# Decay rows of a state-space scan spread by one product each, two small key projections in one job, table loads written ahead, in a two-block model on one core

## The chip, the core and the metric

The kernel runs on one core of a Trainium2 chip. The metric is the device time of one launch in microseconds (us), the median of several runs. PE is the matrix engine (TensorE), DVE the vector engine (VectorE), ACT the scalar engine (ScalarE), POOL the general engine (GpSimd), SP the engine that issues the transfers. The trace of one profiled execution gives every instruction a start, a duration and, where the engine stood idle before it, what ended that idle time.

## The reference, cut to what matters

256 positions of width 1024 go through two blocks. Every matrix product below is a projection with weights that come from main memory.

```python
h = rms_norm(x, norm1_g); u = h @ w_in              # one wide projection, split into:
(dq, dk, dv, iq, ik, iw, nq, nkv, ng, sz, sxbc, sdt, mg) = jnp.split(u, offsets, axis=-1)
# dk: 64 columns, the key of the first attention; ik: 32 columns, the key of its index scores
y_a = dsa_mixer(dq, dk, dv, iq, ik, iw)             # index scores, top 64 keys, softmax
y_b = nsa_mixer(nq, nkv, ng)                        # compressed, selected and window attention
y_c = ssd_mixer(sz, sxbc, sdt)                      # the scan
x = x + mix(y_a, y_b, y_c, mg) @ w_out;  x = x + relu(rms_norm(x) @ w_ff1)**2 @ w_ff2
x = x + even_mixer(rmsnorm(x));  x = x + odd_mixer(rmsnorm(x));  out = rmsnorm(x)

# in nsa_mixer: keys and values, 32 positions at a time, through one matrix each
# in ssd_mixer (32 heads, chunks of 128 positions):
a_cum = jnp.cumsum(dtc * a, axis=2)
seg = a_cum[:, :, :, None] - a_cum[:, :, None, :]
lmat = jnp.exp(jnp.where(tril, seg, -jnp.inf))      # a 128 x 128 matrix of decays for each head and chunk
y_diag = einsum(cb, lmat, dtc, xs)
```

## The kernel before, in words

All weights together are 286 units of 512 KB. SP streams them, one transfer for each, into a ring of five (`ring`). A projection runs at near single-precision accuracy from a rounded format (fp32r): each unit is split by ACT into a rounded part (`ring_hi`, L925, 128x1024) and then, by DVE or POOL, into the remainder (`ring_lo`, L583). A job on PE is 8 blocks of 128x128 weights; each block takes three products of 256 columns (L1850, L1851, L1852: high by high, high by low, low by high), so a job has 24, and its result lands in one of three PSUM slots (`p_proj`). A unit is split two jobs before PE needs it. `on_gpsimd` (L566) says which engine makes the remainder: always POOL in some phases; elsewhere by the number of the unit in the order of the splits, `hi_turn`: POOL where it is even, and in the phases xbc and gate where `hi_turn % 3 > 0`.

The order of all work is written out by hand in `schedule()`, a list of steps; each engine goes through the whole list and does its part of each step, so each engine's queue is in the order of that list, and engines wait for one another only by semaphores.

1. HEAD: eight jobs: iq (2), ik, dk, kc, vc, ks, kw. ik's 32 columns stand four times side by side in its block and dk's 64 columns twice. ACT takes each result out of PSUM (L1046 for ik, four copies of 32 partitions; L1050 for the others), after DVE has scaled it by the norm (L1196). Then the token projections, the eight dq jobs, and, after the first of them, `cmp_mm`: 32 products with 64 output columns and 30 moving columns, 16 for keys and then 16 for values (L1623).
2. From about 117 us the wide phases mg, xbc and sz, with groups of other work between jobs: 48 softmax groups (scores, DVE, ACT and POOL L698, transposes L1695, values L1713); then `prep` groups and 21 `quads` of the scan. In a quad, `uA` puts the cumulated decays of four heads into a score slot, for all 128 rows alike: four f32 products of 128 columns, each with one column of `dta` broadcast as the weights and the triangle `upper` as the moving side (L1753). In the following quad, `uE` takes that slot on ACT (L912, bias by head, L915, L918) and multiplies on POOL (L720, L724); `uB` (L1770, L1773) multiplies it with the values two quads at a time, DVE L1446 and L1451 finish y, and ACT splits y (L946).
3. br_dsa, br_nsa, br_ssd, w_out, ff1, ff2; the even mixer with a layer norm; the odd mixer; the last norm. Norms are a square root on ACT and a reciprocal on DVE. The square root sits in another function table of ACT than Exp, Tanh and the like, so a table load (ACT_TABLE_LOAD) stands right before the square root where the table in place is another one.

Of the kernel before, what the change touches and what calls it, by code (L numbers as in the profile page):

```python
# [11 lines left out]
P = 128  # L12
# [34 lines left out]
PHASES = [("iq", 2, 8), ("ik", 1, 8), ("dk", 1, 8), ("kc", 1, 8), ("vc", 1, 8), ("ks", 1, 8), ("kw", 1, 8),  # L47
# [14 lines left out]
LATE_TAG = {"iq": "h0u", "ik": "h0u", "dk": "h0u", "kc": "h0u", "vc": "h0u", "ks": "h0u", "kw": "h0u", "val_glu": "h2u"}  # L62
HEAD = [("job", "iq", 0), ("job", "iq", 1), ("job", "ik", 0), ("job", "dk", 0), ("job", "kc", 0), ("job", "vc", 0),
# [33 lines left out]
def schedule():  # L97
# [26 lines left out]
    for n, job in enumerate(HEAD):  # L124
# [11 lines left out]
    out += [("scale", HEAD[7])]  # L136
# [28 lines left out]
    prep = [[("btr",)], [("xtr", 0)], [("xtr", 1)], [("st", 0)], [("xtr", 2)], [("st", 1)], [("xtr", 3)],  # L165
# [3 lines left out]
    for i in range(16 + 5):  # L169
# [12 lines left out]
        quads.append(group)  # L182
    quads.append([("ynorm",)])
# [84 lines left out]
    out += even_yb[0:3] + [("lnm", 6), ("lnm", 7)] + [("lns", c) for c in range(8)] + [("lsq", c) for c in range(8)]  # L268
# [61 lines left out]
def psum_tenants(steps):  # L330
# [8 lines left out]
    for s in steps:  # L339
# [7 lines left out]
        elif k == "rgi":  # L347
# [25 lines left out]
def program(nc, x_t, w_stream, w_tok, w_cmp, w_rgi, cols, rows, out):  # L373
# [24 lines left out]
    with ExitStack() as ctx:  # L398
        def sb(name, shape):
            return ctx.enter_context(nc.sbuf_tensor(name, shape, F32))  # L400
# [22 lines left out]
        tok = sb("tok", [P, NT, TOK])  # L423
        sbuf_s = sb("sbuf_s", [P, 4, 512])
# [343 lines left out]
        def _(act):  # L768
# [27 lines left out]
            for s in steps:  # L796
# [5 lines left out]
                if k == "norm":  # L802
# [13 lines left out]
                elif k == "acum":  # L816
# [3 lines left out]
                    act.activation(dec[:, :], dec[:, :], ACT.Exp).then_inc(sem("dec_ready"), 1); note(sem("dec_ready"))  # L820
                elif k == "cmp_mm":
                    ps = take(s)
                    k_cmp, v_cmp = [ps[0:64, 256 * v:256 * v + 2 * N_CMP].rearrange("p (g n) -> p g n", g=2)
# [205 lines left out]
                elif k == "job" and s[1] not in ON_VECTOR:  # L1029
# [905 lines left out]
```

## Time and profile before

| | |
|---|---|
| median of 3 runs | 1080.53 us (1079.93 to 1082.53) |
| the profiled execution | 1083.67 us, span in the trace 1081.9 us |
| mean granted PE clock | 0.986 of full speed |
| PE busy | 1036.1 us, 96% of the span |
| DVE, ACT, POOL busy | 696.6, 610.3, 590.1 us |
| weight units | 286 of 512 KB; remainders: 178 on POOL, 98 on DVE |

A row of a timeline is: start, duration, engine, line, operation, output<-input, partitions x elements, count; in brackets the idle time of the engine before the row and what ended it. With a count over 1, the row stands for that many instructions one behind another, and its duration runs from the first start to the last end. PE's records overlap: an instruction's record is longer than its distance from the next one, so costs on PE are read from starts.

### The profile page before, as it was taken

Reading aid. Unit: us, or ns where it says so; the run is one execution under the profiler, and the core shown is the slowest. Engines: PE = TensorE matmul, PEld = TensorE weight load, DVE = VectorE, ACT = ScalarE, POOL = GpSimd, SP = SyncE. Lnnn points to the kernel's source line nnn. Section 1 sums busy time; section 2 is a strip of 40 time slices with the busy share of each in tenths; the row PEclk is TensorE's granted clock in tenths of the full one; section 3 lists DMA queues with packets and bytes.
Section 4 is the critical chain, followed back from the end, with each engine's and each line's share of the span. In section 5 each row is a group of like instructions: output and inputs, shape, how many; then the busy total and the mean of one; then the engine's idle time right before and its main releaser. Section 6 shows DMA issues by size and latency. Waiting matters only on the chain.

```text
span 1081.9 us, 21332 instructions
## 1 busy us (share of the span) xinstructions
PE 1036.1 (96%) x8145; PEld 983.5 (91%) x8145; DVE 696.6 (64%) x1467; ACT 610.3 (56%) x1229; POOL 590.1 (55%) x448
## 2 busy tenths in 40 slices
PE   8999999999999999989999999999999998999896
PEld 8799988998889989889989999999899987889896
DVE  7869576666663435784485553333799967787864
ACT  5455567776664467653456554444334446468853
POOL 3656345455544479634443443446678874466652
PEclk9999899999999999999999999999999999899998
DMA  8234333343224433234545555555444543534442
GB/s 313 97 119 152 100 116 108 109 137 118 99 98 137 156 118 118 79 112 160 177 156 183 188 176 187 183 181 174 156 172 157 176 155 117 196 136 141 147 163 77
DMA packets 43157, 158.08 MB, mean 146 GB/s; under 512 B 4912, under 2 KB 4912, under 8 KB 42672
## 3 DMA queue, kind: packets, MB, share of 16 engines
q1 hardware_dynamic: 42912, 156.69, 42.5%
q8 instruction: 65, 1.06, 0.4%
q14 instruction: 36, 0.29, 0.1%
q10 hardware_dynamic: 144, 0.03, 0.0%
HBM read 155.65 MB, written 1.05 MB: 145 GB/s over the span
## 4 chain that ended last, share of the span: by engine, by line
PE 74%; DVE 15%; ACT 5%; POOL 3%; issue 3%; DMA 1%; DVEq 0%; SPq 0%; ACTq 0%; POOLq 0%
PE p_proj L1850 20%; PE p_proj L1851 19%; PE p_proj L1852 19%; PE p_score L1685 3%; DVE arena_r L1189 3%; PE p_proj L1835 3%; DVE ring_lo L583 2%; PE p_pv L1713 2%; ACT ring_hi L925 2%; PE p_turn L1695 1%; POOL ring_lo L583 1%; DVE arena L1410 1%; PE p_score L1605 1%; PE p_score L1753 1%; DMA arena<-x_t 1%
## 5 line engine op out<-in xcount | busy, mean ns | idle before, releaser
L1850 PE MATMUL p_proj<-arena_r,ring_hi 128*128 128x256 f32 x2208 | 656.8, 297 | 23.4 <-POOL ring_lo L583 10.6
L1851 PE MATMUL p_proj<-arena_r,ring_hi 128*128 128x256 f32 x2208 | 628.5, 285 | 0.0
L1852 PE MATMUL p_proj<-arena_r,ring_lo 128*128 128x256 f32 x2208 | 628.3, 285 | 0.0
L583 POOL TENSOR_TENSOR ring_lo<-ring,ring_hi 128x1024 fp32r<-128x1024 f32 x178 | 428.2, 2408 | 305.9 <-ACT ring_hi L925 304.8
L1850 PEld LDWEIGHTS p_proj<-arena_r,ring_hi 128*128 128x128 f32 x2208 | 427.1, 193 | 41.1 <-issue 22.5
L1851 PEld LDWEIGHTS p_proj<-arena_r,ring_hi 128*128 128x128 f32 x2208 | 427.5, 194 | 7.5 <-issue 6.0
L1852 PEld LDWEIGHTS p_proj<-arena_r,ring_lo 128*128 128x128 f32 x2208 | 427.0, 193 | 0.0
L925 ACT ACTIVATE ring_hi<-ring 128x1024 fp32r<-128x1024 f32 x276 | 290.2, 1052 | 95.3 <-PE p_proj L1852 92.2
L583 DVE TENSOR_TENSOR ring_lo<-ring,ring_hi 128x1024 fp32r<-128x1024 f32 x98 | 127.1, 1297 | 74.3 <-ACT ring_hi L925 72.7
L698 POOL TENSOR_TENSOR sbuf_s<-sbuf_s,srow 128x256 f32<-128x256 f32 (+1 forms) x48 | 40.8, 850 | 76.0 <-DVE srow L1392 54.0
L948 ACT ACTIVATE arena_r<-arena 128x256 fp32r<-128x256 f32 x108 | 42.4, 409 | 39.8 <-DVE arena L1564 22.6
L591 POOL TENSOR_TENSOR arena_r<-arena,arena_r 128x256 fp32r<-128x256 f32 x59 | 46.3, 802 | 24.0 <-ACT arena_r L948 24.0
L946 ACT ACTIVATE arena_r<-arena,par 128x256 fp32r<-128x256 f32 x48 | 23.6, 503 | 62.5 <-DVE arena L1571 44.7
L1189 DVE SCALAR_TENSOR_TENSOR arena_r<-arena,par,arena_r 128x256 fp32r<-128x256 f32 x48 | 43.5, 907 | 10.3 <-ACT arena_r L946 8.6
L1571 DVE TENSOR_TENSOR arena<-arena,p_proj 128x256 f32<-128x256 f32 x40 | 16.8, 421 | 51.0 <-PE p_proj L1852 50.1
L1081 ACT ACTIVATE th<-p_proj 128x256 f32<-128x256 f32 x44 | 16.9, 384 | 56.5 <-PE p_proj L1852 56.4
L1380 DVE CUSTOM_DVE_ANT_0 sbuf_s<-p_score,caus,nrq 128x128 f32<-128x128 f32 (+1 forms) x64 | 24.2, 415 | 37.6 <-PE p_score L1685 37.3
L1484 DVE SCALAR_TENSOR_TENSOR p_score<-arena,par,p_score 128x256 f32<-128x256 f32 x116 | 47.0, 482 | 1.2
L870 ACT ACTIVATE sbuf_s<-sbuf_s,srow 128x128 f32<-128x128 f32 (+1 forms) x96 | 42.5, 448 | 2.7 <-DVE srow L1380 2.7
L1542 DVE SCALAR_TENSOR_TENSOR arena<-th,p_proj 128x256 f32<-128x256 f32 x44 | 18.5, 421 | 31.9 <-ACT th L1081 30.1
L1835 PE MATMUL p_proj<-arena,ring 128*128 128x256 f32 x160 | 36.5, 381 | 2.1 <-ACT p_proj L1069 1.1
L591 DVE TENSOR_TENSOR arena_r<-arena,arena_r 128x256 fp32r<-128x256 f32 x49 | 27.5, 561 | 17.0 <-ACT arena_r L948 15.3
(294 smaller groups left out, 1149.8 us busy)
## 6 DMA issues: line engine op xcount, KB each, us to landing
ring<-w_stream SPq DMA_DIRECT2D x286, 512.0 KB, 3.2
arena<-w_tok SPq DMA_DIRECT2D x1, 1632.0 KB, 13.0
arena<-w_rgi SPq DMA_DIRECT2D x1, 1536.0 KB, 6.5
arena<-x_t SPq DMA_DIRECT2D x4, 256.0 KB, 6.5
arena<-w_cmp SPq DMA_DIRECT2D x1, 1024.0 KB, 15.1
out_t<-arena SPq DMA_DIRECT2D x4, 256.0 KB, 2.6
par<-cols SPq DMA_DIRECT2D x1, 323.0 KB, 3.2
row<-rows ACTq DMA_DIRECT2D x1, 32.0 KB, 3.4
```

Source lines behind the costliest of these rows:

```text
L583: return eng.tensor_tensor(ring_lo[:, u % RING, :, :].rearrange("p k n -> p (k n)"), ring[:, u % RING, :, :].rearrange("p k n -> p (k n)") ...
L591: return eng.tensor_tensor(lo(c), src(c), hi(c).bitcast(F32), ALU.subtract)
L698: pool.tensor_tensor(p, p, r.unsqueeze(2).to_broadcast([P, 2, kl]), ALU.mult)\
L870: ins = act.activation(p, p, ACT.Exp, bias=srow[:, i % 4, 2 + h:3 + h], scale=-1.0, accum_out=srow[:, i % 4, 4 + h:5 + h])
L925: act.activation(ring_hi[:, hi_slot[u], :, :].rearrange("p k n -> p (k n)"), ring[:, u % RING, :, :].rearrange("p k n -> p (k n)"), ACT.Copy)\
L948: ins = act.activation(hi(c), src(c), ACT.Copy)
L1189: dve.scalar_tensor_tensor(out=lo(c), in0=src(c), scalar=col(GAIN[tag], c), in1=hi(c).bitcast(F32), op0=ALU.mult, op1=ALU.subtract)\
L1484: ins = dve.scalar_tensor_tensor(out=A(AC + cc) if tap == CONV_K - 1 else acc, in0=ub[:, cc, tap:tap + S], scalar=col("even_cw", CONV_K * ...
L1835: mm = pe.matmul(slot(s)[:, 0:S], ring[:, u % RING, b % 8, :], rhs[c], start=(c == 0), stop=(c == n - 1))
L1850: pe.matmul(slot(s)[:, 0:S], w_hi, hi, start=(c == 0), stop=False)
L1851: pe.matmul(slot(s)[:, 0:S], w_hi, lo, start=False, stop=False)
L1852: mm = pe.matmul(slot(s)[:, 0:S], w_lo, hi, start=False, stop=(c == n - 1))
```

## The change

- `ik` and `dk` become one job, `dkik`, whose block holds dk once and ik twice. ACT takes it out with six copies (two for dk, four for ik). HEAD has seven jobs, and there are 285 units. Since the units that follow have their number in the order of the splits lowered by one, `on_gpsimd` gives every second remainder to the other engine wherever it goes by that number.
- `cmp_mm` writes the values' result to partitions 64 to 127, and keys and values alternate.
- `uA` is one fp32r product of 512 columns: weights are a broadcast column of `pick` (two stacked pieces of the identity), the moving side is `arow`, which holds the cumulated decays of four heads in a row, for 16 groups, as rounded rows (partitions 0 to 15) and their remainders (32 to 47). A new step `arow`, in the first prep group, makes it: four products on PE, three copies on ACT, a clearing and a subtraction on DVE. `arow` lies where `tok` lay, so DVE's clearing waits until the last softmax product has read `tok` (`pv_done` at 48).
- `table` steps put the load of the square root's table earlier at four places: norms 3 and 4, the scan's norm, and the layer norm.

The diff, cut to its core:

```diff
-PHASES = [("iq", 2, 8), ("ik", 1, 8), ("dk", 1, 8), ("kc", 1, 8), ...
+PHASES = [("iq", 2, 8), ("dkik", 1, 8), ("kc", 1, 8), ...
+            if q >= 3 and c == 7:
+                out.append(("table", q))
             out.append(("nsq", q, c))
...
-        if n == 7:
+        if n == 6:
             out.append(("cmp_in", 0))
         if n >= 4:
-            out += [("split", "h0", 2 * n - 8), ("split", "h0", 2 * n - 7)]
+            out += [("split", "h0", c) for c in ((0, 1), (2, 3, 4), (5, 6, 7))[n - 4]]
...
-    prep = [[("btr",)], [("xtr", 0)], ...
+    prep = [[("btr",), ("arow",)], [("xtr", 0)], ...
+    quads[17].append(("table", "y"))
...
-    out += even_yb[0:3] + [("lnm", 6), ("lnm", 7)] + ...
+    out += even_yb[0:3] + [("table", "ln"), ("lnm", 6), ("lnm", 7)] + ...
...
+                if k == "table":
+                    act.preload_act_table(ACT.Sqrt)
...
+                elif k == "arow":                       # ACT
+                    ps = take(s)
+                    act.activation(pick[:, :], ident[:, 0:16], ACT.Copy)
+                    act.activation(pick[32:48, :], ident[32:48, 32:48], ACT.Copy)
+                    act.wait_ge(sem("arow_clear"), 1)
+                    act.activation(arow[0:16, :], ps[0:16, :], ACT.Copy)
...
+                elif k == "arow":                       # DVE
+                    dve.wait_ge(sem("pv_done"), 48)
+                    dve.memset(arow[:, :].bitcast(F32), 0.0)
+                    was_read(dve, s)
+                    dve.tensor_tensor(arow[32:48, :], slot(s)[0:16, :], arow[0:16, :].bitcast(F32), ALU.subtract)
...
-                    for v in range(2):                  # PE, cmp_mm
-                        for m in range(16):
-                            mm = pe.matmul(slot(s)[0:64, 256 * v:256 * v + 2 * N_CMP], wcmp[:, v, m, :],
+                    for m in range(16):
+                        for v in range(2):
+                            mm = pe.matmul(slot(s)[64 * v:64 * v + 64, 0:2 * N_CMP], wcmp[:, v, m, :],
...
+                elif k == "arow":                       # PE
+                    for h in range(4):
+                        mm = pe.matmul(slot(s)[0:16, P * h:P * h + P], dta[:, h:64:4], upper[:, :], start=True, stop=True)
...
-                    for h in range(4):                  # PE, uA
-                        n = 32 * t + 4 * hq + h
-                        mm = pe.matmul(slot(s)[:, P * h:P * h + P], dta[:, n:n + 1].to_broadcast([P, P]),
-                                       upper[:, :], start=True, stop=True)
+                    pe.matmul(slot(s), pick[:, i:i + 1].to_broadcast([P, P]), arow[:, :], start=True, stop=True)
...
-        "iq": tiles(iq), "ik": tiles(np.concatenate([ik] * 4, axis=1)), "dk": tiles(np.concatenate([dk, dk], axis=1)),
+        "iq": tiles(iq), "dkik": tiles(np.concatenate([dk, ik, ik], axis=1)),
```

Lines of the changed kernel stand some numbers later (L583 is L588 there, L1380 is L1409, L1388 is L1417, L1410 is L1439, L925 is L945, L991 is L1011, L996 is L1016). The rows below are an engine's instructions in the order of its program, without times.

On DVE, just ahead of the selection for the second half of the first attention's queries (L1410: the convolution of an xbc job; L583: a remainder; L1380: a softmax's numerators and their sum), the order before is:

```order
L1410 SCALAR_TENSOR_TENSOR arena<-p_proj,half,arena 128x253
L1410 SCALAR_TENSOR_TENSOR arena<-p_proj,half,arena 128x254
L1410 SCALAR_TENSOR_TENSOR arena<-p_proj,half,arena 128x255
L583 TENSOR_TENSOR ring_lo<-ring,ring_hi 128x1024
L1380 ISA sbuf_s,srow<-p_score,arena,nrq 128x128
L1380 ISA srow 128x1
```

And in the changed kernel, on the same engine and at the same place:

```order
L1439 SCALAR_TENSOR_TENSOR arena<-p_proj,half,arena 128x253
L1439 SCALAR_TENSOR_TENSOR arena<-p_proj,half,arena 128x254
L1439 SCALAR_TENSOR_TENSOR arena<-p_proj,half,arena 128x255
L1409 ISA sbuf_s,srow<-p_score,arena,nrq 128x128
L1409 ISA srow 128x1
```

The remainder has left DVE's queue here. In the whole stage of mg and xbc, 30 of the 36 remainders stand in POOL's queue, where 18 did.

On ACT, at the program's end (L991: the square of a column block for the last norm; L996: its gain; L804: the square root with its table), the order before is:

```order
L925 ACTIVATE ring_hi<-ring 128x1024
L991 ACTIVATE arena<-arena 128x256
L996 ACTIVATE arena<-arena,par 128x256
L804 ACT_TABLE_LOAD
L804 ACTIVATE root<-p_mean,small 128x256
```

And in the changed kernel, where L809 is the `table` step:

```order
L1016 ACTIVATE arena<-arena,par 128x256
L809 ACT_TABLE_LOAD
L1011 ACTIVATE arena<-arena 128x256
L1016 ACTIVATE arena<-arena,par 128x256
L812 ACTIVATE root<-p_mean,small 128x256
```

The load stood behind the last square and now stands ahead of it.

## Rows read from the trace of the kernel before

**Rows 1.** The page's busy times: us (share of the span) and instructions.
```profile
PE 1036.1 (96%) x8145; PEld 983.5 (91%) x8145; DVE 696.6 (64%) x1467; ACT 610.3 (56%) x1229; POOL 590.1 (55%) x448
```

**Rows 2.** PE's waits: us in total, times, longest us.
```profile
PE p_proj L1850 <- POOL ring_lo L583: 10.6, 12, 2.5
```

**Rows 3.** Timeline of PE in the head, in job dq 0 and at `cmp_mm`.
```profile
35.06 0.35 PE L1850 MATMUL p_proj<-arena_r,ring_hi 128*128 128x256 f32 x1 [0.47 <-POOL ring_lo L583]
...
49.94 0.28 PE L1851 MATMUL p_proj<-arena_r,ring_hi 128*128 128x256 f32 x1
...
52.58 0.28 PE L1852 MATMUL p_proj<-arena_r,ring_lo 128*128 128x256 f32 x1
52.79 3.92 PE L1623 MATMUL p_score<-arena 128*64 128x30 f32 x64
```

**Rows 4.** Timeline of PE around the first uA, and at the first uB.
```profile
383.30 1.05 PE L1753 MATMUL p_score<-upper,dta 128*128 128x128 f32 x8
384.11 0.36 PE L1850 MATMUL p_proj<-arena_r,ring_hi 128*128 128x256 f32 x1
...
399.32 1.09 PE L1770 MATMUL p_pv<-sbuf_s,arena 128*64 128x128 f32 x16
```

**Rows 5.** Timelines at the 14th uA: ACT, then PE.
```profile
439.02 0.51 ACT L946 ACTIVATE arena_r<-arena,par 128x256 fp32r<-128x256 f32 x1 [5.28 <-DVE arena L1451]
...
443.35 1.16 PE L1753 MATMUL p_score<-upper,dta 128*128 128x128 f32 x8 [1.83 <-ACT sbuf_t L915]
```

**Rows 6.** Windows: us, busy (count) of PE, PEld, DVE, ACT, POOL; granted clock, DMA.
```profile
390.60:437.60 47.00, 44.69 (x412) 42.50 (x411) 23.02 (x54) 35.53 (x86) 46.62 (x32) 1.00 0.34 113
152.00:298.00 146.00, 144.36 (x1148) 128.84 (x1149) 99.06 (x310) 101.36 (x275) 75.69 (x62) 1.00 0.32 109
487.40:490.80 3.40, 3.40 (x19) 3.40 (x18) 2.49 (x4) 0.00 (x0) 0.00 (x0) 0.50 0.02 6
920.90:927.70 6.80, 6.01 (x28) 6.04 (x29) 3.06 (x4) 1.76 (x3) 3.03 (x2) 0.50 0.71 284
```

**Rows 7.** Timeline at 146 to 154 us: DVE, then PE.
```profile
145.90 1.23 DVE L583 TENSOR_TENSOR ring_lo<-ring,ring_hi 128x1024 fp32r<-128x1024 f32 x1
...
150.89 1.10 PE L1685 MATMUL p_score<-kk_d,arena 128*128 128x512 f32 x2 [0.74 <-DVE arena L1332]
153.36 0.36 PE L1850 MATMUL p_proj<-arena_r,ring_hi 128*128 128x256 f32 x1 [1.37 <-issue]
```

**Rows 8.** Timeline of all engines at 482 to 487 us.
```profile
482.47 1.76 DVE L1457 RECIPROCAL p_mean<-root 128x256 f32<-128x256 f32 x1
...
483.00 2.37 POOL L583 TENSOR_TENSOR ring_lo<-ring,ring_hi 128x1024 fp32r<-128x1024 f32 x1 [2.81 <-ACT ring_hi L925]
...
484.26 2.20 DVE L583 TENSOR_TENSOR ring_lo<-ring,ring_hi 128x1024 fp32r<-128x1024 f32 x1
...
486.61 0.36 PE L1850 MATMUL p_proj<-arena_r,ring_hi 128*128 128x256 f32 x1 [1.97 <-DVE ring_lo L583]
```

**Rows 9.** Timelines at 912 to 922 us: POOL, then PE.
```profile
912.02 4.50 POOL L591 TENSOR_TENSOR arena_r<-arena,arena_r 128x256 fp32r<-128x256 f32 x5
919.20 2.35 POOL L583 TENSOR_TENSOR ring_lo<-ring,ring_hi 128x1024 fp32r<-128x1024 f32 x1 [2.68 <-ACT ring_hi L925]
...
921.69 0.55 PE L1850 MATMUL p_proj<-arena_r,ring_hi 128*128 128x256 f32 x1 [2.32 <-POOL ring_lo L583]
```

**Rows 10.** Timeline of the last norm, PE and ACT and DVE.
```profile
1071.71 0.42 ACT L991 ACTIVATE arena<-arena 128x256 f32<-128x256 f32 x1 [3.50 <-DVE arena L1571]
...
1072.18 0.70 PE L1594 MATMUL p_mean<-arena,mean_d 128*128 128x256 f32 x2 [0.17 <-ACT arena L991]
1072.54 1.28 ACT L804 ACT_TABLE_LOAD   x1
1073.84 0.47 ACT L804 ACTIVATE root<-p_mean,small 128x256 f32<-128x256 f32 x1
1074.44 1.76 DVE L1167 RECIPROCAL p_mean<-root 128x256 f32<-128x256 f32 x1 [2.77 <-ACT root L804]
```

More of the change, by code:

```diff
@@ L164, in schedule @@
         soft.append(group)
-    prep = [[("btr",)], [("xtr", 0)], [("xtr", 1)], [("st", 0)], [("xtr", 2)], [("st", 1)], [("xtr", 3)],
+    prep = [[("btr",), ("arow",)], [("xtr", 0)], [("xtr", 1)], [("st", 0)], [("xtr", 2)], [("st", 1)], [("xtr", 3)],
             [("st", 2)], [("xtr", 4)], [("st", 3)], [("xtr", 5)], [("xtr", 6)], [("xtr", 7)],
@@ L267, in schedule @@
     assert conv == 30
-    out += even_yb[0:3] + [("lnm", 6), ("lnm", 7)] + [("lns", c) for c in range(8)] + [("lsq", c) for c in range(8)]
+    out += even_yb[0:3] + [("table", "ln"), ("lnm", 6), ("lnm", 7)] + [("lns", c) for c in range(8)] + [("lsq", c) for c in range(8)]
     out += [even_yb[3], ("lnv",)]
@@ L346, in psum_tenants @@
             add("score", s, "D")
-        elif k == "rgi":
+        elif k in ("rgi", "arow"):
             add("score", s, "AD")
@@ L423, in program @@
         tok = sb("tok", [P, NT, TOK])
+        arow = under("arow", [P, 512], NT * TOK * 4)
+        pick = ctx.enter_context(nc.sbuf_tensor("pick", [P, 16], F32R))
         sbuf_s = sb("sbuf_s", [P, 4, 512])
@@ L801, in _ @@
                 k = s[0]
-                if k == "norm":
+                if k == "table":
+                    act.preload_act_table(ACT.Sqrt)
+                elif k == "norm":
                     ps = take(s)
@@ L1260, in _ @@
                         .then_inc(sem("decarg_ready"), 1); note(sem("decarg_ready"))
+                elif k == "arow":
+                    dve.wait_ge(sem("pv_done"), 48)
+                    dve.memset(arow[:, :].bitcast(F32), 0.0).then_inc(sem("arow_clear"), 1); note(sem("arow_clear"))
+                    was_read(dve, s)
+                    dve.tensor_tensor(arow[32:48, :], slot(s)[0:16, :], arow[0:16, :].bitcast(F32), ALU.subtract)\
+                        .then_inc(read["score", "D"], 1); note(read["score", "D"])
                 elif k == "cmp_in":
@@ L1276, in _ @@
                     src, w, _ = qn[i]
-                    was_read(dve, ("cmp_mm",) if i == 3 else ("job", ("dk", "ks", "kw")[i], 0))
+                    was_read(dve, ("cmp_mm",) if i == 3 else ("job", ("dkik", "ks", "kw")[i], 0))
                     dve.tensor_tensor(th[:, i % 2, 0:w], src, src, ALU.mult).then_inc(sem("qsq_ready"), 1); note(sem("qsq_ready"))
@@ L1638, in _ @@
                     readers_done(pe, s)
-                    was_read(pe, ("job", "ik", 0))
+                    was_read(pe, ("job", "dkik", 0))
                     ps = slot(s).rearrange("p (h k) -> p h k", h=2)[:, :, 0:kl]
@@ L1748, in _ @@
                     i = s[1]
[L1749 removed]
                     readers_done(pe, s)
[L1751 to L1755 removed]
+                    if i == 0:
+                        pe.wait_ge(sem("pick_ready"), 2)
+                        was_read(pe, ("arow",), "D")
+                    pe.matmul(slot(s), pick[:, i:i + 1].to_broadcast([P, P]), arow[:, :], start=True, stop=True)\
+                        .then_inc(filled["score"], 1)
                 elif k == "uB":
```

33 lines of the change are left out of this document (22 added, 11 removed).

## The prediction

> **What bounds the kernel now.** The page's busy times come first: PE is busy 96% of the span, and DVE, ACT and POOL between 55% and 64% [rows 1]. So a product that PE no longer runs is worth its full distance to the next one, unless a wait opens in its place. The list of PE's waits comes second: the largest item is the remainders that POOL makes, 10.6 us in 12 waits, none above 2.5 us [rows 2]; all others are smaller. Third come the timelines at the places that the change touches, read for the distance between starts, since PE's records overlap. Fourth come the windows, for engines that are full in one stage though not over the span, and for the granted clock [rows 6].
>
> **The change part by part.** The working is made against the profiled execution, 1083.67 us (its span is 1081.9, and 1.8 lies outside). The median of the runs shown, 1080.53, is 3.1 us lower; I take the sum off the median.
>
> *One job less in the head.* In dq 0 the second product starts at 49.94 and the last, 22 later, at 52.58 [rows 3]: 0.12 us each. A job of 24 is 2.88 us. The PE gap of 0.47 before the job kw, at 35.06, was a remainder on POOL [rows 3]; that unit now goes to DVE, which takes 1.23 [rows 7] where POOL takes 2.4 [rows 8]. I count 0.4 of it: -3.3. ACT's two more copies for the joined job lie beside PE's next job. One transfer, one rounding and one remainder go as well, all beside PE. What is late next is the input of `cmp_mm`, which DVE makes between the head's scalings; PE did not wait there, and no row gives its slack. If it comes as late as before, the whole term is lost: 0 to -3.4.
>
> *`cmp_mm`.* 64 records in 3.92 us [rows 3], the last of 0.22, so 0.059 apart. uB, whose heads alternate between the two halves of the output columns, has 16 records in 1.09 [rows 4]: 0.055 apart, with 128 moving columns each, while uA's records with as many columns stand 0.11 apart (1.05 less the last record's 0.28, over 7) [rows 4]. So in uB two records of different halves share the time of one. If the new order does this for 30 columns, 32 pairs at 0.059 take 1.9 and 1.9 are saved. But uB's two weight loads would also fit one behind the other into a pair's 0.11, so its rows don't exclude that loads are the limit of `cmp_mm`, and then nothing is saved: 0 to -1.9. I take -1.9, since the nearest row shows the overlap.
>
> The Trainium skill, TensorEngine Tiling (Array Packing), Instruction Overhead, speaks against it: every product costs some 60 cycles whatever its columns, and one should not take a tiling factor from a dimension that is already small, as 30 columns are. If that cost is paid in one queue for both halves, the term is 0 and the sum 1.9 higher. The same page's Key Properties let tiles load and multiply in parallel, and by that the term stands. The trace has no alternating products with fewer than 128 columns, so it can't decide.
>
> *uA.* The first uA starts at 383.30 and the next product at 384.11 [rows 4]: 0.81. The new one has 512 columns in fp32r; 256 took 0.12, so 0.24 by columns. The other end is the f32 rate, at which uA's own four times 128 columns took 0.81. I take 0.24, as the format is that of the 0.12 rows: 0.57 less, sixteen times, -9.1. The step `arow` gives back one old uA, 0.8, on PE. Its three copies on ACT (at most 0.5 each, as L946's [rows 5]) and two operations on DVE stand in the first prep group; the copies put off the roundings behind them by up to 1.5 us. DVE's clearing waits for the last softmax product; behind it on DVE stand the next convolutions and remainders, and PE's arow consumers are quads later. Cover gone, 1.5 us; I take 0. So -8.3.
>
> What hides some of it: in 390.6 to 437.6 POOL is busy 46.62 of 47.0 us [rows 6], so this stage is as much POOL's as PE's. POOL's queue gets one remainder more (the first of br_nsa) and one less (the last of mg). PE's uA get shorter ten times here, 5.7 us. The gap before the 14th uA ends at 443.35, and the uB behind it is the consumer of what POOL finishes at about 437.6, so PE can come forward by some 6 us (443.35 less 437.6) before POOL holds it: it just fits. That gap of 1.83 [rows 5] hangs on ACT, which sat idle for 5.28 us until DVE had finished y [rows 5], a chain that starts at an earlier uB. Only two uA lie between that uB and the gap, and their saving goes into the gap: +1.1. Term -7.2, bounds -2 (POOL holds PE) to -9.
>
> *Table loads.* In the last norm, the sum ends at 1072.18 + 0.70 = 1072.88, while the load occupies 1072.54 to 1073.82 and the square root starts at 1073.84 [rows 10]. ACT is idle 3.50 us before 1071.71 [rows 10], so the load fits in there, and the root comes 0.9 earlier: -0.9 (0 to -1.3). At the scan's norm DVE's reciprocal stands at 482.47 behind DVE's own queue; there and at the other two places I count nothing (each between -1.3 and +1.3, the load's length, should ACT's next rounding be what PE waits for).
>
> *Remainders that change engine.* Three places. (a) Up to 150 us three remainders leave DVE, the last of them at 145.90 with 1.23 us, ahead of the selection whose end PE awaits with 0.74, and of the scores behind it, 1.37 [rows 7]. Up to 2.1 go; I take -1.5. (b) br_ssd's first unit: its remainder on DVE starts only at 484.26, behind a reciprocal of 1.76, and takes 2.20 beside POOL's of 483.00 [rows 8] where alone it took 1.23 [rows 7]. It goes to POOL, idle 2.81 us before 483.00 [rows 8]. PE's gap of 1.97 goes, and with it perhaps the stretch at half clock, 487.4 to 490.8, granted 0.50 (1.2 in place of 2.4 GHz) [rows 6], worth 1.7: I take half of that, -2.9. (c) The remainder of even_ya's second unit at 919.20 took 2.35 on POOL, and PE stood 2.32 [rows 9]; DVE does it in 1.23. The first unit goes to POOL, between the L591 pieces at 912.02 to 916.5 [rows 9], and comes perhaps 1.5 later. I take -1.9; with the half clock of 920.9 to 927.7 [rows 6], 3.4 us, up to -5.3; 0 at the other end.
>
> *What opens.* PE comes earlier against engines that don't. I put +3: one new stretch of 3.4 us at half clock (1.7), and 1.3 of waits. Ends 0 and +8.
>
> Sum: -3.3 -1.9 -7.2 -0.9 -1.5 -2.9 -1.9 +3.0 = -16.6. Profiled 1067.1; median **1064**.
>
> **The rivals.**
> *Parity gives more.* The gaps at 150, 484 and 919 go with both half-clock stretches: 2.1 + 3.7 + 5.3 in place of 6.3, and nothing opens: -16.6 - 4.8 - 3.0 = -24.4, 1056. For it: these gaps hang on one remainder each. Against: the clock fell after the gaps at 484 and 919 and not after the 1.37 before 153.36 (152 to 298 stands at 1.00) [rows 6, 7]; what sets it off isn't plain from that, so it can fall elsewhere.
> *The products give less.* The 512 columns run as two passes (0.48: 5.3 in place of 9.1), the halves of `cmp_mm` don't overlap (1.9), and POOL, full in the quads, takes 2 more: -16.6 + 7.7 = -8.9, 1071.5. For it: POOL's 46.62 of 47.
> *No change.* The freed PE time turns into waits everywhere, since POOL and DVE keep their load: within 3 us of 1080. Against: PE waits only 10.6 us for POOL's remainders in all [rows 2].
> *Slower: POOL's queue in the mg and xbc stage.* Twelve remainders of 2.4 us move to POOL, 29 us in this stage; between 152 and 298 POOL goes from 75.69 of 146 [rows 6] to about 102. The softmax's scalings stand in the same queue, and PE's transposes wait for them. Where such a scaling falls behind a remainder, PE stalls up to 2.4. At 1.4 us for each of the twelve the gain is gone; at 1.9, 22.8 - 16.6 = +6, 1087. Against: POOL would be at 70%, DVE is freed of as many and feeds the scalings earlier, and PE is at 144.36 of 146 there now.
>
> **How the numbers follow.** Forecast 0.53 (own range 1059 to 1069), more from parity 0.18, less from the products 0.22, no change 0.04, slower 0.03. About 0.3% or 3.2 us is what a measurement can tell here. Faster 0.93, same 0.04, slower 0.03. The range reaches to both neighbours: 1056 to 1072; beyond it lie the last two cases and the ends of the second and third.
>
> **What the profile after would show.** Head: dq 0 starts some 3.3 us earlier, and no wait opens at `cmp_mm`. `cmp_mm` in about 2 us, or 3.9 if the halves don't overlap. uA as one row, the next start 0.24 behind it, or 0.48 or 0.8. The last square root right behind the last sum, the load before the last square. PE's gaps at 150, 484 and 919 gone or moved, and the clock after them. The forecast is wrong if POOL's remainders in mg and xbc appear among PE's waits with more than some 5 us, if PE waits for L724 in the quads, or if new stretches at half clock add more than 4 us.

## The result, and the profile after

The kernel after takes 1074.51 us (median of 5 runs, 1073.92 to 1074.97), the one before beside it 1080.53: a ratio of 0.9941, 95% interval 0.9924 to 0.9958. It is faster by 6.0 us where 16.6 were forecast, and 1074.5 lies outside the range of 1056 to 1072. The profiled execution took 1074.58 (span 1072.9), so 9.1 less than the profiled one of before, which stood 3.1 above its median.

The page's busy times and the two groups of remainders, of after; beside them the group on DVE of before (form and count, then busy us and mean ns, then idle time ahead of it).

```profile
PE 1024.6 (95%) x8017; PEld 969.2 (90%) x8017; DVE 703.4 (66%) x1456; ACT 610.5 (57%) x1232; POOL 612.1 (57%) x459
...
L588 POOL TENSOR_TENSOR ring_lo<-ring,ring_hi 128x1024 fp32r<-128x1024 f32 x189 | 454.8, 2409 | 301.3 <-ACT ring_hi L945 300.4
L588 DVE TENSOR_TENSOR ring_lo<-ring,ring_hi 128x1024 fp32r<-128x1024 f32 x86 | 120.8, 1404 | 106.1 <-ACT ring_hi L945 105.1
```

```profile
L583 DVE TENSOR_TENSOR ring_lo<-ring,ring_hi 128x1024 fp32r<-128x1024 f32 x98 | 127.1, 1297 | 74.3 <-ACT ring_hi L925 72.7
```

Against [rows 1], PE's busy time fell by 11.5 us and its idle time rose by 2.5 (span less busy: 45.8, then 48.3). DVE makes 12 remainders fewer, yet is busy 6.8 us longer, and the mean of the remainders it still makes rose by 0.1 us. Nothing in the work of a remainder has changed, so something holds DVE while it counts as busy. PE's waits say where that matters (total us, times, longest):

```profile
PE p_proj L1883 <- POOL ring_lo L588: 11.1, 13, 2.5
PE p_mean L1815 <- ACT th L998: 3.7, 2, 2.9
PE p_proj L1883 <- POOL arena_r L596: 3.6, 3, 2.8
PE p_proj L1883 <- DVE ring_lo L588: 2.8, 2, 2.4
...
PE p_score L1657 <- DVE arena L1299: 2.4, 1, 2.4
```

The first row answers to [rows 2] and hardly grew. The wait for L1299, the input of `cmp_mm`, is new. It is the first large loss in the order of time; the timelines of all engines there, of after:

```profile
47.32 5.11 DVE L1299 TENSOR_TENSOR arena<-arena,par 64x120 f32<-64x120 f32 x8
...
48.82 2.37 POOL L588 TENSOR_TENSOR ring_lo<-ring,ring_hi 128x1024 fp32r<-128x1024 f32 x1 [5.31 <-ACT ring_hi L945]
...
52.57 3.50 PE L1657 MATMUL p_score<-arena 128*64 128x30 f32 x64 [2.43 <-DVE arena L1299]
```

And the same place before, DVE and POOL:

```profile
48.52 2.98 DVE L1270 TENSOR_TENSOR arena<-arena,par 64x120 f32<-64x120 f32 x8
...
51.52 2.37 POOL L583 TENSOR_TENSOR ring_lo<-ring,ring_hi 128x1024 fp32r<-128x1024 f32 x1 [7.17 <-ACT ring_hi L925]
```

Before, DVE's eight products ended at 51.50 and POOL's remainder started at 51.52. After, one job less on PE brings that remainder (dq's third unit) forward to 48.82, into the middle of the eight. They take 5.11 in place of 2.98: the one that starts beside the remainder gets its result only behind the remainder's end. Three more places of after show the same form, on DVE and POOL, in the order of time:

```profile
141.75 2.36 POOL L588 TENSOR_TENSOR ring_lo<-ring,ring_hi 128x1024 fp32r<-128x1024 f32 x1
141.86 2.52 DVE L1393 TENSOR_TENSOR arena<-arena,cvis 128x240 f32<-128x240 f32 x1
...
398.02 3.01 DVE L596 TENSOR_TENSOR arena_r<-arena,arena_r 128x256 fp32r<-128x256 f32 x2 [5.76 <-ACT arena_r L968]
398.22 2.54 POOL L588 TENSOR_TENSOR ring_lo<-ring,ring_hi 128x1024 fp32r<-128x1024 f32 x1
401.27 1.42 POOL L596 TENSOR_TENSOR arena_r<-arena,arena_r 128x256 fp32r<-128x256 f32 x2
...
481.94 2.37 POOL L588 TENSOR_TENSOR ring_lo<-ring,ring_hi 128x1024 fp32r<-128x1024 f32 x1 [3.04 <-ACT ring_hi L945]
481.99 2.61 DVE L1593 TENSOR_TENSOR arena<-arena,sqb 128x256 f32<-128x256 f32 x1
```

L1593 has a median of 0.42 us over its 16 instructions; at 481.99 it takes 2.61 and ends at 484.60, behind the remainder's end at 484.31. At a fourth place it is a multiplication of the scan on POOL, L725, that stands beside L1593, ahead of the `th` that PE waits for:

```profile
454.39 1.29 POOL L725 TENSOR_TENSOR vcl<-vcl,arena 128x512 f32<-128x512 f32 x1 [1.53 <-ACT sbuf_s L938]
454.44 1.52 DVE L1593 TENSOR_TENSOR arena<-arena,sqb 128x256 f32<-128x256 f32 x1
```

What PE pays at the four, in the order of time:

```profile
146.56 0.36 PE L1883 MATMUL p_proj<-arena_r,ring_hi 128*128 128x256 f32 x1 [1.95 <-issue]
...
402.05 0.58 PE L1883 MATMUL p_proj<-arena_r,ring_hi 128*128 128x256 f32 x1 [2.82 <-POOL arena_r L596]
...
459.07 2.08 PE L1815 MATMUL p_mean<-th,mean_d 128*128 128x256 f32 x4 [2.90 <-ACT th L998]
...
486.00 0.55 PE L1883 MATMUL p_proj<-arena_r,ring_hi 128*128 128x256 f32 x1 [2.42 <-DVE ring_lo L588]
```

And the windows behind these gaps, of after (columns as in [rows 6]): the granted clock is 0.50, 1.2 in place of 2.4 GHz, so each costs PE up to half its length.

```profile
52.36:55.77 3.41, 3.20 (x61) 3.23 (x62) 3.30 (x6) 0.00 (x0) 0.00 (x0) 0.50 0.11 44
147.93:151.34 3.41, 3.41 (x19) 3.08 (x19) 3.07 (x12) 1.77 (x5) 0.32 (x2) 0.50 0.00 0
400.52:407.35 6.83, 5.30 (x22) 5.05 (x23) 4.45 (x12) 4.13 (x11) 6.83 (x8) 0.50 0.00 0
458.55:461.96 3.41, 2.89 (x9) 2.48 (x10) 2.45 (x6) 3.41 (x9) 1.21 (x1) 0.50 0.05 19
485.85:489.26 3.41, 3.26 (x15) 3.29 (x16) 2.50 (x5) 0.00 (x0) 0.00 (x0) 0.50 0.09 37
```

What came as forecast, in rows of after: the wide uA, and the tail, where the root starts 0.03 behind the end of the sum (before, 0.96 [rows 10]).

```profile
384.42 0.39 PE L1787 MATMUL p_score<-arow,pick 128*128 128x512 f32 x1
384.65 0.28 PE L1883 MATMUL p_proj<-arena_r,ring_hi 128*128 128x256 f32 x1
...
1064.08 0.70 PE L1623 MATMUL p_mean<-arena,mean_d 128*128 128x256 f32 x2 [0.17 <-ACT arena L1011]
1064.81 0.47 ACT L812 ACTIVATE root<-p_mean,small 128x256 f32<-128x256 f32 x1 [0.39 <-PE p_mean L1623]
```

### The profile page after: what moved, and what is told of

It is laid out like the page before. It is cut to its first block, busy times and chain, and to the rows that moved or that the text cites. A ratio compares the mean times of both kernels' runs of the same rounds, so it can differ in the third digit from the quotient of the medians.

```text
span 1072.9 us, 21066 instructions
## 1 busy us (share of the span) xinstructions
PE 1024.6 (95%) x8017; PEld 969.2 (90%) x8017; DVE 703.4 (66%) x1456; ACT 610.5 (57%) x1232; POOL 612.1 (57%) x459
## 4 chain that ended last, share of the span: by engine, by line
PE 70%; DVE 14%; ACT 6%; POOL 4%; issue 3%; DMA 1%; SPq 0%; DVEq 0%; ACTq 0%; POOLq 0%
PE p_proj L1883 19%; PE p_proj L1885 19%; PE p_proj L1884 19%; PE p_score L1719 3%; PE p_proj L1868 3%; DVE ring_lo L588 3%; POOL ring_lo L588 2%; ACT ring_hi L945 2%; PE p_pv L1747 2%; DVE arena_r L1212 2%; PE p_turn L1729 1%; DVE arena L1439 1%; DMA ring<-w_stream 1%; ACT arena_r L966 1%; DVE arena L1299 1%
## 5 line engine op out<-in xcount | busy, mean ns | idle before, releaser
L1883 PE MATMUL p_proj<-arena_r,ring_hi 128*128 128x256 f32 x2200 | 653.1, 297 | 23.1 <-POOL ring_lo L588 11.1
L588 POOL TENSOR_TENSOR ring_lo<-ring,ring_hi 128x1024 fp32r<-128x1024 f32 x189 | 454.8, 2409 | 301.3 <-ACT ring_hi L945 300.4
L945 ACT ACTIVATE ring_hi<-ring 128x1024 fp32r<-128x1024 f32 x275 | 289.1, 1052 | 89.6 <-PE p_proj L1885 83.4
L588 DVE TENSOR_TENSOR ring_lo<-ring,ring_hi 128x1024 fp32r<-128x1024 f32 x86 | 120.8, 1404 | 106.1 <-ACT ring_hi L945 105.1
L1409 DVE CUSTOM_DVE_ANT_0 sbuf_s<-p_score,caus,nrq 128x128 f32<-128x128 f32 (+1 forms) x64 | 24.2, 415 | 46.5 <-PE p_score L1719 46.1
L1212 DVE SCALAR_TENSOR_TENSOR arena_r<-arena,par,arena_r 128x256 fp32r<-128x256 f32 x48 | 42.0, 874 | 11.1 <-ACT arena_r L966 9.6
L1513 DVE SCALAR_TENSOR_TENSOR p_score<-arena,par,p_score 128x256 f32<-128x256 f32 x116 | 47.0, 482 | 1.2
L1226 DVE SCALAR_TENSOR_TENSOR arena<-p_proj,rinv 128x256 f32<-128x256 f32 x32 | 13.6, 424 | 36.6 <-PE p_proj L1885 36.5
L1439 DVE SCALAR_TENSOR_TENSOR arena<-p_proj,half,arena 128x253 f32<-128x253 f32 (+2 forms) x72 | 34.7, 482 | 2.6
```

Source lines behind the costliest of these rows:

```text
L588: return eng.tensor_tensor(ring_lo[:, u % RING, :, :].rearrange("p k n -> p (k n)"), ring[:, u % RING, :, :].rearrange("p k n -> p (k n)") ...
L945: act.activation(ring_hi[:, hi_slot[u], :, :].rearrange("p k n -> p (k n)"), ring[:, u % RING, :, :].rearrange("p k n -> p (k n)"), ACT.Copy)\
L1212: dve.scalar_tensor_tensor(out=lo(c), in0=src(c), scalar=col(GAIN[tag], c), in1=hi(c).bitcast(F32), op0=ALU.mult, op1=ALU.subtract)\
L1439: ins = dve.scalar_tensor_tensor(out=dst[:, back:S], in0=ps[:, 0:S - back], scalar=w, in1=dst[:, back:S], op0=ALU.mult, op1=ALU.add)
L1513: ins = dve.scalar_tensor_tensor(out=A(AC + cc) if tap == CONV_K - 1 else acc, in0=ub[:, cc, tap:tap + S], scalar=col("even_cw", CONV_K * ...
L1883: pe.matmul(slot(s)[:, 0:S], w_hi, hi, start=(c == 0), stop=False)
```

## The experiments

The theory: the parts gain about what the sum says, and the rest is lost where a remainder on POOL falls beside a DVE operation whose result PE is about to need. Two rivals: the shifted parity is at fault as such (POOL has 11 remainders more); or the products gain less than counted. Ratios are to the kernel before on the same chip, with 95% intervals; parts are put into before, or taken out of after.

**e1_merge**: before with the joined job alone, the old parity kept by a term in `on_gpsimd`.

```diff
-PHASES = [("iq", 2, 8), ("ik", 1, 8), ("dk", 1, 8), ...
+PHASES = [("iq", 2, 8), ("dkik", 1, 8), ...
...
-                return hi_turn[u] % 3 > 0
-            return hi_turn[u] % 2 == 0
+                return (hi_turn[u] + (1 if u >= 3 else 0)) % 3 > 0
+            return (hi_turn[u] + (1 if u >= 3 else 0)) % 2 == 0
```

> The kernel before with only the joined job dkik, and every remainder on the engine that had it before. Collision theory (an operation of DVE that starts beside a remainder of POOL is held to the remainder's end): job dq 0 starts about 2.7 to 3.3 us earlier, but the remainder of dq's third unit then falls into DVE's input operations of cmp_mm, one of them takes about 2.5 us where it takes 0.36 alone, PE waits about 2.4 us there, and of the 3.3 no more than 1 is left: 1079.5 to 1081. Rival (the head's gain stands and the loss lies elsewhere): no such wait, 1077 to 1077.5.

Measured: 1.0025 (1.0008 to 1.0042), 1082.47 us: a job less on PE, and slower. DVE, POOL and PE at `cmp_mm`:

```profile
48.74 4.94 DVE L1294 TENSOR_TENSOR arena<-arena,par 64x120 f32<-64x120 f32 x8
51.02 2.51 POOL L583 TENSOR_TENSOR ring_lo<-ring,ring_hi 128x1024 fp32r<-128x1024 f32 x1 [5.72 <-ACT ring_hi L940]
...
53.82 4.61 PE L1652 MATMUL p_score<-arena 128*64 128x30 f32 x64 [1.48 <-DVE arena L1294]
```

The collision comes without the shift, so at this place the parity isn't its cause.

**e2_ua**: before with `arow`, `pick` and the wide uA alone.

```diff
-    prep = [[("btr",)], [("xtr", 0)], ...
+    prep = [[("btr",), ("arow",)], [("xtr", 0)], ...
...
-                    for h in range(4):
...
+                    pe.matmul(slot(s), pick[:, i:i + 1].to_broadcast([P, P]), arow[:, :], start=True, stop=True)\
+                        .then_inc(filled["score"], 1)
```

> The kernel before with only the arow step and the 512-column uA. If PE's time decides: each uA 0.57 to 0.66 shorter, arow 0.8 to 1.2, 1071 to 1072. If POOL's full queue in the quads and the clock after the new gaps take part of it: PE waits 2 to 3 us for the first attention's split on POOL near 400 us and a stretch at half clock stands behind it, 1074 to 1077.

Measured: 0.9963 (0.9952 to 0.9975), 1076.76: 4 us of the 7.2. The wait for the split of br_dsa is 2.82 as in after, and the window behind it is at half clock as there:

```profile
401.90:408.73 6.83, 6.33 (x36) 5.33 (x34) 3.19 (x6) 2.91 (x9) 6.70 (x6) 0.50 0.20 76
```

**e3_keep**: after, with the old parity.

```diff
+                return (hi_turn[u] + (1 if u >= 3 else 0)) % 3 > 0
+            return (hi_turn[u] + (1 if u >= 3 else 0)) % 2 == 0
```

> The changed kernel with every remainder on the engine that had it before the change. If the shifted parity is what ate the gain (11 remainders more on POOL, more operations of DVE held): 1069 to 1072, and the time by which DVE's operations are held falls from 80 us to about 65. If the shift is a gain as predicted: 1077 to 1080. If it is neutral: 1073 to 1076.

Measured: 0.9960 (0.9945 to 0.9975), 1076.08, so 1.6 us above after, with overlapping intervals. dq 0 starts at 49.3 (after: 46.93), and the gap of after at 146 us isn't there: what the shift gains in the head it loses again, but for little or nothing. The wait before `cmp_mm` stands here too, 1.49, and dq 1 starts where it does in after (55.95 and 55.99). Far fewer remainders of DVE start beside one of POOL, 6 in place of 20, and the kernel is no faster: their number alone isn't what ate the gain.

**e4_cmpwait**: after, and POOL holds dq's third remainder back until DVE has made the input of `cmp_mm`.

```diff
+                    if unit_of[s[1]] == "dq" and unit_of[s[1] - 2] == "dq" and unit_of[s[1] - 3] != "dq":
+                        pool.wait_ge(sem("kcp_ready"), 4)
```

> The changed kernel, in which POOL begins the remainder of dq's third unit only when DVE has made cmp_mm's input (that unit is needed 9 us later). Collision theory: DVE's eight operations take 3 us in place of 5.1, PE's wait of 2.43 before cmp_mm falls under 0.5, the stretch at half clock at 52 us goes, and cmp_mm takes 1.9 us: 3 to 4 us less at job dq 1, and 1070 to 1072 in all if nothing gives it back. Rival (the input is late for another reason, such as DVE's load): wait unchanged, 1074.5. If it is given back at the selection near 145 us: dq 1 earlier by 3 to 4 us, but 1073.5 to 1074.5.

Measured: 0.9920 (0.9903 to 0.9937), 1071.48: by the medians 3.0 us less than after, from one wait on another engine. The interval overlaps after's a little, so the size isn't clear of noise; in the rows of the two profiles dq 1 starts 4.1 earlier (55.99, then 51.87). DVE, POOL, PE, and the window behind:

```profile
46.75 2.98 DVE L1301 TENSOR_TENSOR arena<-arena,par 64x120 f32<-64x120 f32 x8
49.81 2.36 POOL L588 TENSOR_TENSOR ring_lo<-ring,ring_hi 128x1024 fp32r<-128x1024 f32 x1 [6.86 <-DVE arena L1301]
...
49.88 2.06 PE L1659 MATMUL p_score<-arena 128*64 128x30 f32 x64 [0.31 <-DVE arena L1301]
...
51.87:58.70 6.83, 6.83 (x57) 6.73 (x55) 4.19 (x7) 3.99 (x9) 3.73 (x3) 1.00 0.26 100
```

With the remainder apart, the eight products take their 2.98 again, the wait shrinks to 0.31, `cmp_mm` takes 2.06 and the clock stays at 2.4 GHz. dq 1 now starts at 51.87, 4.8 before its old 56.63; the terms of the head and `cmp_mm` were 5.2 together.

**e5_flip**: before with the shifted parity alone.

```diff
-                return hi_turn[u] % 3 > 0
-            return hi_turn[u] % 2 == 0
+                return (hi_turn[u] + (-1 if u >= 4 else 0)) % 3 > 0
+            return (hi_turn[u] + (-1 if u >= 4 else 0)) % 2 == 0
```

> The kernel before with nothing but the shifted parity: 11 remainders more on POOL, 285 splits become 286 as before. If moved remainders are a gain as predicted (150, 484 and 919 us): 1074 to 1077. If the gaps they close open elsewhere (DVE's operations held beside the new neighbours on POOL): within 2 us of 1080.5, and the gap near 484 comes back at br_ssd's second unit. If POOL's queue is overloaded: above 1083.

Measured: 1.0008 (0.9995 to 1.0022), 1082.08: nothing, where the three terms came to 6.3. 23 remainders of DVE start beside one of POOL, where 4 did before. At br_ssd the gap has only gone one unit on, POOL and DVE beside each other, then PE:

```profile
489.45 2.51 POOL L583 TENSOR_TENSOR ring_lo<-ring,ring_hi 128x1024 fp32r<-128x1024 f32 x1 [3.24 <-ACT ring_hi L940]
489.76 3.28 DVE L583 TENSOR_TENSOR ring_lo<-ring,ring_hi 128x1024 fp32r<-128x1024 f32 x1
...
493.19 0.36 PE L1876 MATMUL p_proj<-arena_r,ring_hi 128*128 128x256 f32 x1 [2.37 <-DVE ring_lo L583]
```

Up to even_ya the start of each job is up to 5.3 us later than before; even_ya and gate give 5.7 back.

**e6_cmp**: before with `cmp_mm` in the new order alone.

```diff
-                    for v in range(2):
-                        for m in range(16):
+                    for m in range(16):
+                        for v in range(2):
```

> The kernel before with only the alternating order of cmp_mm. If the halves overlap: cmp_mm takes 1.9 us in place of 3.9 and job dq 1 starts 1.9 us earlier; in all 1077.5 to 1079 if nothing gives it back, 1080 if the next waits do. If loads are the limit: 3.9 us and 1080.5.

Measured: 0.9979 (0.9967 to 0.9991), 1078.35, and the 3.92 of [rows 3] is 2.06:

```profile
52.94 2.06 PE L1649 MATMUL p_score<-arena 128*64 128x30 f32 x64
```

So halves with 30 columns do overlap: of the two sections of the Trainium skill's TensorEngine Tiling (Array Packing), Key Properties held, and the cost in Instruction Overhead isn't paid in one queue by both.

**e7_dsa**: after, with one remainder (unit 88, br_dsa's second, the one of 398.22) on DVE.

```diff
+            if u in {88: False}:
+                return {88: False}[u]
```

> The changed kernel with one remainder (br_dsa's second unit, the one that stands on POOL from 398.2 to 400.8) on DVE. If that remainder is what makes PE wait 2.82 us near 399 (POOL's split behind it, and DVE's split held beside it for 2.4 us): the wait falls under 1.2 us, the stretch at half clock of 6.8 us behind it goes, 3.5 to 5 us less at br_dsa 1, and 1069.5 to 1072 in all if it isn't given back in the quads that follow; 1073.5 to 1074.5 if POOL's load or ACT there gives it back. Rival (the split is late because of ACT or of the sums before it): the wait stays above 2 us.

Measured: 0.9960 (0.9944 to 0.9976), 1076.88, no gain. The wait of 2.82 is gone, but two others in the same job grew: br_dsa's first job waits 1.74 and 0.92, where after waits 0.39 and 2.82. And at 123 us, long before the program differs, two remainders now lie beside each other, which in the profile of after come one behind the other. DVE and POOL of e7_dsa, and PE's wait:

```profile
122.94 2.37 POOL L590 TENSOR_TENSOR ring_lo<-ring,ring_hi 128x1024 fp32r<-128x1024 f32 x1 [1.31 <-ACT ring_hi L947]
122.99 3.40 DVE L590 TENSOR_TENSOR ring_lo<-ring,ring_hi 128x1024 fp32r<-128x1024 f32 x1
...
127.11 0.47 PE L1700 MATMUL p_score<-kk_c,arena 128*128 128x64 f32 x1 [2.66 <-DVE srow L1411]
```

The same two of after:

```profile
124.52 1.26 DVE L588 TENSOR_TENSOR ring_lo<-ring,ring_hi 128x1024 fp32r<-128x1024 f32 x1
...
126.01 2.37 POOL L588 TENSOR_TENSOR ring_lo<-ring,ring_hi 128x1024 fp32r<-128x1024 f32 x1 [1.31 <-ACT ring_hi L945]
```

So a collision can come and go between executions of the same instructions, by which of two engines starts first. That is why one profile isn't enough to price a place.

**e8_combo**: e4_cmpwait, and four remainders at the places of the waits put by hand (88 to DVE, 98 and 104 to POOL, 105 to DVE).

```diff
+            if u in {88: False, 98: True, 104: True, 105: False}:
+                return {88: False, 98: True, 104: True, 105: False}[u]
```

> The changed kernel with POOL's wait of the earlier run before dq's third unit, br_dsa's second remainder on DVE, br_nsa's fourth and br_ssd's second on POOL and br_ssd's third on DVE. Collision theory: the waits at 50, 399, 456 and 483 us shrink from 2.4, 2.8, 2.9 and 2.4 to about 0.3, 1.0, 1.8 and 0: 1064 to 1067. Rival (freed time always turns into another wait): 1070 to 1072.

Measured: 0.9869 (0.9851 to 0.9886), 1065.93. The wait of 2.90 is gone (the product of 459.07 starts at 450.16 here without one); one of 1.02 stands at 460.95, two jobs on, where after had none. The one of 2.42 at 486 is gone too; the window there, at full clock with PE busy throughout:

```profile
480.00:492.00 12.00, 12.00 (x102) 12.00 (x102) 6.26 (x8) 4.86 (x6) 6.48 (x5) 1.00 0.52 188
```

**e9_mergewait**: e1_merge with e4's wait on POOL.

```diff
+                        pool.wait_ge(sem("kcp_ready"), 4)
```

> The kernel before with the joined job (every remainder where it was before), and POOL beginning the remainder of dq's third unit only when DVE has made cmp_mm's input. Collision theory: the joined job's loss in the first run was that one collision and the clock behind it, so here the head's gain stands: dq 1 starts 2.5 to 3.4 us earlier than before, 1077 to 1078.5. Rival (the joined job itself gains nothing, whatever POOL does): 1080.5 to 1082.5.

Measured: 0.9985 (0.9972 to 0.9998), 1078.30: 4.2 us less than e1_merge. In the rows of the two profiles 2.1 stand at dq 1 (58.36, then 56.23), behind the wait, and 4.4 at nq's first job (87.45, then 83.05), behind e1_merge's stretch at half clock from 56.71 to 63.54. So that is the price of the collision there, with the clock behind it. But dq 1 starts only 0.4 earlier than before. With the old parity the joined job's gaps (0.58, 0.39, 0.70 and 0.52 us, for its copies on ACT and for remainders on POOL) eat the job that was saved. The head's 3.4 needs both the joined job and the shift.

**e10_table**: before with the `table` steps alone.

```diff
+            if q >= 3 and c == 7:
+                out.append(("table", q))
...
+    quads[17].append(("table", "y"))
...
+    out += even_yb[0:3] + [("table", "ln"), ("lnm", 6), ...
```

> The kernel before with only the four table loads moved. The prediction's term: 0.9 us less in the last norm and nothing elsewhere, 1079.7. If the load ahead of ACT's rounding delays a unit elsewhere: 1080.5 to 1082.

Measured: 0.9993 (0.9981 to 1.0006), 1079.95. The 0.9 of the tail is within what this can tell; the profile after shows it.

**e11_nodsa**: e8_combo without unit 88.

```diff
-            if u in {88: False, 98: True, 104: True, 105: False}:
+            if u in {98: True, 104: True, 105: False}:
```

> The best version so far without its change at 399 us: br_dsa's second remainder stays on POOL. If that remainder's place is worth what its wait and the half clock behind it cost: 1069 to 1071, and a stretch of 6.8 us at half clock near 400 us in the profile. If it is worth nothing, as it looked when it was tried alone: 1065 to 1067.

Measured: 0.9854 (0.9836 to 0.9872), 1064.29 (4 runs). Unit 88 brings nothing that can be told from none, though the half clock of 398.90 to 405.73 is back in the profile without it. The rows say why it's little: without it PE waits 0.39, 2.82 and 0.67 in br_dsa's first job, with it (e8_combo) 1.73 and 1.59, so 3.9 becomes 3.3.

**e12_combo2**: e8_combo, and two more remainders on DVE (31 in xbc, 247 in even_ya).

```diff
-            if u in {88: False, 98: True, 104: True, 105: False}:
+            if u in {88: False, 98: True, 104: True, 105: False, 31: False, 247: False}:
```

> The best version so far with two more remainders off POOL: xbc's fourth unit (which stands beside the operation of DVE that is held 2.52 us near 142 us) and even_ya's seventh (1.6 us of PE's wait near 932 us), both on DVE. If each closes its gap: 1 to 2 us near 142, 1.6 near 932, 1062 to 1064. If the remainder on DVE takes the same time from the selection there: 1064 to 1066.

Measured: 0.9832 (0.9818 to 0.9846), 1062.39 (4 runs): the best version, faster than both kernels by intervals that don't meet. The two units themselves bring little by the rows: the wait of 1.95 before xbc's third job goes and one of 1.37 comes back before the fourth; even_ya's seventh job waits 0.29 in place of 1.61, and the first of xr 1.61 in place of 0.57. The busy times of its page:

```profile
PE 1017.0 (96%) x8017; PEld 962.0 (91%) x8017; DVE 699.7 (66%) x1458; ACT 610.3 (58%) x1232; POOL 608.4 (57%) x457
```

PE executes as many products as in after, 8017, and is busy 7.6 us less. The mean granted clock is 0.993 of full speed where both before and after have 0.986. Summed over the stretches granted 0.50, PE is busy 10.2 us at half clock here and 24.9 in after (22.4 before); the last stretch of each profile, behind PE's last product, holds none of it. Half of the difference, 7.3, is an estimate of what the clock gives back, and it is nearly all of the 7.6.

## Why the prediction was wrong

The direction was right and the amount was not. Each term against the two profiled executions, by how much earlier a job starts after than before (dq 0 2.7, dq 1 0.6, xbc's fourth unit 0.7, br_ssd's first 6.1 and second 3.5, even_ya's first 1.9 and third 7.7, the end 9.0):

| term | forecast | measured | by |
|---|---|---|---|
| head | -3.3 | -3.4 | -2.7 at dq 0, and iq itself starts 0.7 later |
| `cmp_mm` and its input | -1.9 | +2.1 | -2.7 to -0.6 |
| parity (a), up to xbc | -1.5 | -0.1 | -0.6 to -0.7 |
| uA, `arow` | -7.2 | -5.4 | -0.7 to -6.1 |
| parity (b), br_ssd | -2.9 | +2.6 | -6.1 to -3.5 |
| between br_ssd and even_ya | | +1.6 | -3.5 to -1.9 |
| parity (c), even_ya | -1.9 | -5.8 | -1.9 to -7.7 |
| tail | -0.9 | -0.9 | root behind the sum |
| what opens | +3.0 | | in the rows above |

The rows come to -9.3; iq's later start (+0.7) and 0.4 more gained by the last job make it the 9.0 of the span. In the row of uA 0.6 is lost ahead of the first prep group (0.67 at xbc's fourth unit, 0.05 at sz's seventh). Of the row between br_ssd and even_ya, 1.3 falls on even_yb's last job. PE stands idle 2.5 us ahead of it in both profiles; in after a stretch at half clock follows, and before none does:

```profile
909.11:912.52 3.41, 3.41 (x16) 3.41 (x17) 3.10 (x8) 2.65 (x6) 3.41 (x4) 0.50 0.04 12
```

```profile
912.00:916.00 4.00, 3.71 (x29) 3.57 (x30) 3.73 (x7) 2.51 (x6) 4.00 (x6) 1.00 0.09 34
```

**The step that failed first** is "PE did not wait there, and no row gives its slack", behind which `cmp_mm`'s input was left at no cost. The trace of before gives it: POOL's remainder started 0.02 us behind the end of DVE's last product, and the change brings that remainder forward. The place cost 2.43 of waiting and a `cmp_mm` at half clock; e4_cmpwait removed both and restored the two terms (dq 1 4.8 earlier than before, of 5.2), and by the medians 3.0 in all.

**The parity terms** failed for the same reason. They were made from the durations that DVE and POOL have alone (1.23, 2.4), and from one place each. A remainder that leaves DVE for POOL is a hold for DVE's next operation, and the unit behind it takes the opposite way: (b)'s gap went, and another came one unit on (e5_flip, and 2.42 in after). That is the largest miss of the table, +2.6 for -2.9. The shift alone gained the kernel nothing. A fourth place, gate's third job, wasn't counted: PE's wait of 2.34 there and the half clock behind it went, and waits of 1.61 (even_ya's seventh job) and 1.60 (gate's first, 0.25 before) came. (c) went past the end of its bounds, since the stretch at half clock went with the gap: the window of after there, to be held against the one at 920.90 in [rows 6].

```profile
916.00:930.00 14.00, 13.59 (x112) 13.30 (x111) 9.73 (x14) 6.43 (x12) 4.83 (x2) 1.00 0.79 287
```

**What opens** was +3, the right kind at too small a size. The waits for L1299, br_dsa's split, `th` and br_ssd's second unit are 2.43, 2.82, 2.90 and 2.42 where the same products waited 0, 0.49, 1.75 and 0 before: 8.3 more, against gaps of 1.97 and 2.32 that went. A stretch at half clock stands behind each of the four, so that the mean clock, 0.986, is no higher than before (which had such stretches at the last two places too, at 463.52 and 487.41).

**uA** itself came as forecast, 0.23 from one start to the next (0.24), and the `arow` step cost 1.2 at sz's eighth job (0.8). What hides it was too small: e2_ua alone measured 3.9 of the 7.2. "POOL can hold PE" had a bound of -2; it held it at one place, where the split of br_dsa stands in POOL's queue behind a remainder (2.82), and two smaller waits in that job shrank by 1.4.

**Taking the sum off the median** cost 3.1 more: the profiled run of before, 1083.67, stood above all five timed ones beside after (1078.61 to 1082.53), and part of what the sum removes (the stretches at half clock in (b) and (c)) need not stand in a median run. This is argued, not shown.

Of the rivals, "products give less" named a loss that didn't occur (one pass, halves overlap), and only its POOL clause did. "Slower by POOL's queue in mg and xbc" is refuted: PE's waits for POOL's remainders went from 10.6 to 11.1 us in the whole kernel, and none of its waits names the softmax's scaling on POOL. "Parity gives more" (1056) is what e8_combo and e12_combo2 come near, 1065.9 and 1062.4, with remainders put by hand, not by the shift.

**What holds DVE.** All rows above fit one rule: a DVE operation whose two inputs both lie outside PSUM, and which starts while POOL makes a remainder (or L725's product), does its work only behind the remainder. It takes 2.52, 2.61, 3.28 or 3.40 us for work of 0.4 to 1.26, and ends behind POOL by a little less than its time alone (0.27 and 0.29 for work of 0.41 and 0.42, 1.08 for a remainder's 1.23); POOL's own time stays at 2.36 to 2.54. The whole trace of after agrees: 20 of DVE's 86 remainders start beside one of POOL's, and each ends 1.08 to 1.09 behind it (before, 4 of 98 do). The order decides, since at 19.15 us of after it is POOL's remainder that starts second, beside one that DVE makes from 18.73 to 19.96, and takes 3.07. Operations with one input in PSUM aren't held: L1513 takes 0.48 to 0.49 each of the 232 times that it reads and writes PSUM, half of them begun beside a remainder. The Trainium skill, SBUF — State Buffer, section "SBUF: two separate sides", describes such a hold: DVE and GpSimd share one pair of ports, which whoever starts first keeps for a whole instruction. The rows of DVE agree with it (0.42 alone, 2.61 beside a remainder). That it is the port and not another shared resource was not tried, though the operations with PSUM point that way; that separating the two in time ends it is shown by e4_cmpwait.

**Open**: why the clock fell behind even_yb's gap in after and not before, why the medians differ by 6.0 where the two profiles differ by 9.1, and what unit 88's remainder is worth beyond the rows of one profile.

## What to carry to other kernels

Before moving or removing work ahead of a full engine, look at which operations of two coupled engines just miss each other: a start 0.02 us behind an end is not slack but a collision that is about to happen. Price an operation by what it takes beside its new neighbours, not by its duration alone, and test a gain made of several parts in pairs: here neither the joined job (e1_merge, e9_mergewait) nor the shift (e5_flip) alone brings dq 0 forward by more than some 0.5 us, and both together by 2.7. (That the parts alone sum to -0.3% and together make -0.6% isn't proof of it, with five intervals of some 0.15% each way.) After such a change, go through the waits again, separate a collision with a wait on the other engine, and place the few units at the waits by hand: that brought twice what the change itself did. Look each time where a closed wait comes back.

## What was not expected of the hardware

The half-clock stretches of before and after that hold work of PE stand behind idle times of PE of 1.75 to 2.90 us, but not behind each of them (2.06 us before 438.66 of after has none), and not each time. The gap of 2.5 ahead of even_yb's last job, above, is one case. The same two gaps at 150 us (0.74 and 1.37) are followed by full clock in the profile of before and by a lower one in that of e10_table, whose program is the same up to there. The two windows, before and then e10_table (the columns of [rows 6]):

```profile
148.00:156.00 8.00, 5.88 (x46) 4.71 (x45) 6.71 (x23) 5.20 (x15) 4.64 (x5) 1.00 0.20 67
```

```profile
148.00:156.00 8.00, 5.88 (x33) 4.71 (x32) 5.57 (x20) 3.98 (x10) 5.23 (x4) 0.79 0.20 68
```

So a stretch seen in one profile is a chance of that loss, not its price.
